# Reading the pages of keys and values two keys to a partition, pages in pairs over even and odd partitions

## Chip, core and metric

The kernel runs on one core of one Trainium2 chip. The metric is the device time of one launch in microseconds, lower is better.

## What is computed

One step of a one-layer decoder for a prompt (1024 tokens) and for 8 sampled sequences (8 new tokens each) that share all weights. Per layer: a projection, differential attention (4 heads of 128, two softmax maps a head) beside a gated recurrence, an output projection with LayerNorm, a feed-forward part that picks 16 of 16384 single-neuron experts for each of 8 retrieval heads, and a gated output. The change touches the attention of the sampled sequences only. Each has 4096 past keys and values in 32 pages of 128 keys, picked by a page table:

```python
past_k = cache_k[l][page_table].reshape(bd, past, ATTN_HEADS, 2, QK_DIM)
past_v = cache_v[l][page_table].reshape(bd, past, ATTN_HEADS, V_DIM)
s = jnp.einsum('bqhmd,bkhmd->bhmqk', q, k) * (QK_DIM ** -0.5)
p = jax.nn.softmax(jnp.where(mask, s, -jnp.inf), axis=-1)
w = p[:, :, 0] - lam * p[:, :, 1]
o = jnp.einsum('bhqk,bkhd->bqhd', w, v)
```

All is float32. A page of keys (or of values) is 128 rows of 512 floats, 256 KB, contiguous in HBM. Past keys are seen by every new token, so their order within the softmax and the weighted sum is free as long as keys and values have the same.

## The kernel before

The program has stages one after the other. The prompt's projection, recurrence and attention come first (to about 657 us of the span). Then comes a block of "slots" in which the 8 sampled sequences are attended one after the other, 32 slots each (`attend_pe`, `attend_act`, `attend_dve`), while the same engines also make the prompt's expert queries (line 1307), their scores (L1346) and the top-16 ranking, all in a fixed order of slots that is written out at build time. GpSimd in this block scatters the gates of chosen experts to HBM (`scatter_pool`, L1759), 384 indirect DMAs that accumulate single floats. After the sequences the block has a tail (hot gates, output projection of the samples, their queries), to about 1480 us. A barrier ends the block, and the last stage, all the expert work, begins with its gathers and dense loads.

For one sequence i the pages come in 16 groups of 4 (GP = 4, NG = 8): G 0 to 7 are keys, 8 to 15 values. The Sync engine (SP) runs `pages` (L1497): for each page it may wait in `page_free` until the buffer is free, reads the page's number from the page table in SBUF into a register (`value_load`, L1511), and issues one DMA of the page (L1513). Groups go in turn to NPB = 3 buffers `pg[...]` of 4 pages (two lie in w_room, the third in u), but for group 11, which has `late_pages`, a room that is free once the keys are done. `page_group` makes TensorE (PE) wait for all four DMAs of a group. SP has nothing else to do in this block than pages and a few small loads, so its order is that of the pages: after group 15 of one sequence follows group 0 of the next.

On PE, a key slot transposes two pages (`page_turn_pe`, L1538: 4 heads a page, into a PSUM bank that ACT copies out at L1548), and every second slot has the scores of a whole group (L1558). Slots 16 to 19 are the softmax over 4104 columns on DVE and ACT. In slots 20 to 31, weights (L1607) are turned and applied to the value groups (`values_pe`, L1629). `page_free` waits on the count of transposed pages (`ktp`) when a buffer held keys, and on the group's value matmuls (`pgfree`) when it held values. So SP can fetch value groups 8 to 11 while the keys and the softmax are worked on, and must wait before group 12 until the matmuls of group 8 are through.

Of the kernel before, what the change touches and what calls it, by code (L numbers as in the profile page):

```python
# [36 lines left out]
PAST, PAGE = 4096, 128  # L37
NPG = PAST // PAGE
# [43 lines left out]
def rows(dram, start, n):  # L82
    return dram[bass.ds(start, n), :]
# [1005 lines left out]
def peer(nc, a, o, maker, ident, cbase, smask, hmask, sel, g_row, qTs, kTs, mixS, x1_d, ffn_d, gate_d, hot_d, s_gz, wq, ring, s_wq):  # L1089
# [8 lines left out]
    GP = 4  # L1098
# [5 lines left out]
    with ExitStack() as ctx:  # L1104
# [147 lines left out]
        s = {n: sem("s_e_" + n) for n in names}  # L1252

        def wait(eng, sm, value):
            if value > 0:
                eng.wait_ge(sm, value)
# [229 lines left out]
        def turn_of(i, G):  # L1486
            return TURNS * i + (G if G < LATE_G else G - 1)

        def page_free(sp, at, n):
            i, r = at // TURNS, at % TURNS  # L1490
            if r < NG:
                sp.wait_ge(s["ktp"], i * NPG + r * GP + n + 1)
            elif n == 0:
                G = r if r < LATE_G else r + 1
                sp.wait_ge(s["pgfree"], i * NG + G - NG + 1)

        def pages(sp, i, between):  # L1497
            for G in range(2 * NG):
                between(G)
                at = turn_of(i, G)  # L1500
                dst, done = (late_pages, s_late) if G == LATE_G else (pg[at % NPB], s_pg[at % NPB])
                src = a["cache_k"] if G < NG else a["cache_v"]
                if G == NG:
                    wait(sp, s["O"], i)
                    sp.dma_start(vnew[:], rows(o["v_sample"], i * DS, DS)).then_inc(s["vn"], 16)
                if G == LATE_G:
                    sp.wait_ge(s["S"], i * (NG + 1) + NG)
                for n in range(GP):
                    if G != LATE_G and at >= NPB:
                        page_free(sp, at - NPB, n)  # L1510
                    page = sp.value_load(pt[0:1, bass.ds(i * NPG + (G % NG) * GP + n, 1)], min_val=0,  # L1511
                                         max_val=src.shape[0] // PAGE - 1)
                    sp.dma_start(dst[:, n, :], src[bass.ds(page * PAGE, PAGE), :]).then_inc(done, 16)  # L1513

        def page_group(pe, i, G):
            if G == LATE_G:
# [145 lines left out]
        while q < NQUAD:  # L1662
            x = max(QUAD_AT, default=MIXED + 1) + 1
            n = min(3 if x <= MIXED + 8 else 2, NQUAD - q)
# [10 lines left out]
        while step < NBAT * 2 * KC:  # L1675
            c = x % SEQ_SLOTS
            n = 3 if x < 5 or 16 <= c < 20 else 0 if c % 8 == 7 or c in (3, 11, 27) or x == 6 else 1
# [692 lines left out]
        with nc.Block() as block:  # L2370
            @block.sync
            def _(sp):
# [13 lines left out]
                for i in range(DB):  # L2386
                    pages(sp, i, rows_between if i == 0 else lambda G: None)
# [259 lines left out]
```

## Time and profile before

| | |
|---|---|
| median of 3 runs | 3601.15 us (3589.3 to 3601.79) |
| the profiled execution | 3599.13 us, its span 3597.4 us |
| mean granted TensorE clock | 0.969 of full speed |
| PE busy | 3386.9 us, 94% |
| GpSimd (POOL) busy | 2046.4 us, 57% |
| DVE busy | 2623.4 us, 73% |
| bytes moved | 1023.34 MB, mean 284 GB/s |
| page loads | 512 DMAs of 256 KB from SP (134 MB) |

The span is divided into 40 slices of 90 us. The slices 7 to 14 are the sampled sequences. In the rows below, a timeline row has start, length, engine, line, operation and count; its length runs from the start of the first to the end of the last of the merged instructions. SPq is SP's own sequence of instructions: a DMA's row there is its issue, not its transfer. Rows on one source line give the count and min/median/max of the duration in ns. In the DMA rows, the last number is the busy time of the packets as a share of 16 DMA engines over the stretch.

### The profile page before, as it was taken

How to read it: one execution, taken by the hardware profiler on the slowest of the kernel's cores; microseconds unless marked ns; L12 is line 12 of the kernel's file. 1: busy time of each engine (PE TensorE's matmuls, PEld its weight loads, DVE VectorE, ACT ScalarE, POOL GpSimd, SP SyncE). 2: the span in 40 equal slices, each digit the busy share in tenths (PEclk: the TensorE clock that was granted, in tenths of full speed). 3: DMA queues.
4: the chain of work that ended last, by engine and by line, in shares of the span. 5: the costliest groups of instructions: out<-in, count | busy, mean ns of one | idle time of the engine just before them, and what ended most of it. 6: DMA issues, size and time to landing. Idle time of an engine off the chain costs nothing.

```text
span 3597.4 us, 41304 instructions
## 1 busy us (share of the span) xinstructions
PE 3386.9 (94%) x12551; PEld 1758.9 (49%) x12551; DVE 2623.4 (73%) x5429; ACT 842.8 (23%) x1785; POOL 2046.4 (57%) x1620
## 2 busy tenths in 40 slices
PE   8999799899899987989999999999999999999887
PEld 5676464444444445644444444444444444444343
DVE  3444574377778875578887888887888788888884
ACT  2333560343344335311111111111111111111021
POOL 0000100068888888477777777776777677777540
PEclk9999899999999977999999999999999999999999
DMA  4000631578888885999999999999999999999961
GB/s 147 30 29 15 250 140 70 173 196 219 203 208 213 226 199 115 318 367 407 406 406 400 404 405 402 402 394 406 406 402 401 397 395 407 404 404 395 360 216 42
DMA packets 410615, 1023.34 MB, mean 284 GB/s; under 512 B 93965, under 2 KB 130030, under 8 KB 406834
## 3 DMA queue, kind: packets, MB, share of 16 engines
q0 software_dynamic: 221184, 604.27, 46.1%
q1 hardware_dynamic: 175138, 394.69, 31.5%
q10 hardware_dynamic: 14096, 22.02, 1.8%
q8 instruction: 90, 1.47, 0.2%
q14 instruction: 107, 0.88, 0.1%
HBM read 972.05 MB, written 48.77 MB: 284 GB/s over the span
## 4 chain that ended last, share of the span: by engine, by line
POOL 21%; DMA 19%; issue 9%; DVE 7%; PE 2%; ACT 0%; DVEq 0%; SPq 0%; ACTq 0%; POOLq 0%
DMA u<-in_peer_u,idx_all 18%; POOL v L2137 11%; POOL u L2129 10%; DVE u L2147 2%; DVE facc L2175 1%; PE e_b L2291 1%; DVE wq L2175 1%; PE e_b L2062 1%; DMA w_room<-x_scratch 1%; DVE k_room L2077 1%; PE e_b L2279 0%; DVE w_room L2361 0%; DVE ln_st L1060 0%; DVE w_room L1073 0%; DVE w_room L2332 0%
## 5 line engine op out<-in xcount | busy, mean ns | idle before, releaser
L2129 POOL DMA_INDIRECT u<-in_peer_u,idx_all x576 | 729.6, 1267 | 406.0 <-DVE act L2147 253.5
L2062 PE MATMUL e_b<-w_room,e_room 128*128 128x512 f32 x2048 | 909.7, 597 | 22.6 <-DVE k_room L2077 11.8
L2147 DVE CUSTOM_DVE_ANT_0 u<-u,xb 128x1024 f32<-128x1024 f32 x576 | 705.8, 1226 | 296.9 <-DMA u<-in_peer_u,idx_all 263.1
L2030 PE MATMUL e_b<-wq 128*128 128x512 f32 x2048 | 900.6, 593 | 0.0
L2137 POOL DMA_INDIRECT v<-in_peer_v,idx_all x576 | 686.9, 1193 | 215.5 <-issue 177.5
L1759 POOL DMA_INDIRECT gate_scratch<-e_room,slot_of x384 | 603.8, 1573 | 202.0 <-issue 121.7
L2062 PEld LDWEIGHTS e_b<-w_room,e_room 128*128 128x128 f32 x2048 | 391.8, 192 | 520.8 <-issue 494.8
L2030 PEld LDWEIGHTS e_b<-wq 128*128 128x128 f32 x2048 | 379.6, 190 | 429.3 <-issue 429.3
L2175 DVE SCALAR_TENSOR_TENSOR facc<-v,w,facc 128x1024 f32<-128x1024 f32 x317 | 406.8, 1283 | 1.4
L2175 DVE SCALAR_TENSOR_TENSOR wq<-v,w,wq 128x1024 f32<-128x1024 f32 x254 | 325.9, 1283 | 0.5
L2023 ACT ACTIVATE wq<-e_b 128x512 f32<-128x512 f32 x256 | 140.4, 594 | 734.8 <-PE e_b L2016 519.9
L2036 ACT ACTIVATE wq<-e_b 128x512 f32<-128x512 f32 x128 | 76.4, 597 | 747.0 <-PE e_b L2030 595.6
L812 POOL MEMSET qz<- 128x1024 f32 x1 | 1.0, 951 | 376.8 <-POOLq L110 376.8
L445 PE MATMUL p_bank<-w_in,wq 128*128 128x512 f32 (+1 forms) x432 | 186.9, 592 | 0.0
L2077 DVE TENSOR_TENSOR k_room<-k_room,e_b 128x512 f32<-128x512 f32 x248 | 158.6, 679 | 8.5 <-PE e_b L2062 8.5
L2016 PEld LDWEIGHTS e_b<-ident,wq 128*128 128x128 f32 x1024 | 121.0, 142 | 72.6 <-issue 72.6
L1548 ACT ACTIVATE w_room<-e_b 128x512 f32<-128x512 f32 x256 | 139.6, 596 | 59.0 <-PE e_b L1538 44.5
L1307 PE MATMUL e_b<-wq 128*128 128x512 f32 x256 | 137.6, 648 | 12.2 <-PEq L110 11.3
L2291 PE MATMUL e_b<-wq,e_room 128*128 128x512 f32 (+1 forms) x288 | 132.0, 614 | 14.0 <-DVE w_room L2351 9.0
L2016 PE MATMUL e_b<-ident,wq 128*128 128x128 f32 x1024 | 134.4, 275 | 5.6 <-PEq L2370 5.6
L439 PE MATMUL p_bank<-wq,w_in 128*128 128x128 f32 (+1 forms) x1152 | 133.0, 279 | 0.9 <-issue 0.9
L439 PEld LDWEIGHTS p_bank<-wq,w_in 128*128 128x128 f32 x1152 | 132.2, 195 | 1.3 <-issue 1.3
(382 smaller groups left out, 3575.0 us busy)
## 6 DMA issues: line engine op xcount, KB each, us to landing
wq<-in_peer_u SPq DMA_DIRECT2D x128, 512.0 KB
w_room<-in_peer_v SPq DMA_DIRECT2D x128, 512.0 KB
w_room<-in_cache_k SPq DMA_DIRECT2D x192, 256.0 KB
w_room<-in_cache_v SPq DMA_DIRECT2D x160, 256.0 KB
gate_scratch<-zeros SPq DMA_DIRECT2D x24, 1024.0 KB, 26.8
u<-in_cache_v SPq DMA_DIRECT2D x96, 256.0 KB
wq<-gate_scratch SPq DMA_DIRECT2D x96, 256.0 KB
u<-in_cache_k SPq DMA_DIRECT2D x64, 256.0 KB
```

The source lines that it names most:

```text
L439: last = pe.matmul(bank[:, c * P:c * P + R], w_in[:, k, col + c * P:col + c * P + P], xT[:, k, 0:R], start=(k == 0), stop=(k == KC - 1))
L445: last = pe.matmul(bank[0:R, :], xT[:, k, 0:R], w_in[:, k, col:col + AW], start=(k == 0), stop=(k == KC - 1))
L1759: pool.indirect_dma_start(gate_d[m].rearrange("e (t o) -> (e t) o", o=1), bass.IndirectOffsetOnAxis(ap=slot_of[:, m, h, j:j + 1], axis=0), ...
L2016: last = pe.transpose(TQ[r][:, k * P:k * P + P], Ud[c % NUD][:, at:at + P], ident[:])
L2030: last = pe.matmul(AQ[c % 2][:, 0:DT], UT[c % 2][:, k, :], x1Td[:, k, :], start=(k == 0), stop=(k == KC - 1))
L2062: last = pe.matmul(OQ[i % 2][b][:], WT[n % 2][:, c, m * P:m * P + P], Vd[(4 * n + c) % NVD][:, b * 512:b * 512 + 512], start=(c == 0), sto ...
L2077: dve.tensor_tensor(part, part, OQ[i % 2][b][:], ALU.add).then_inc(s["dadd"], 1)
L2129: pool.indirect_dma_start(u[x % NU], None, a["peer_u"], bass.IndirectOffsetOnAxis(ap=idx_all[:, t, h, j:j + 1], axis=0)).then_inc(s_u[x % ...
L2137: pool.indirect_dma_start(v[y % NV], None, a["peer_v"], bass.IndirectOffsetOnAxis(ap=idx_all[:, t, h, j:j + 1], axis=0)).then_inc(s_v[y % ...
L2147: dve.tensor_tensor_reduce(u[x % NU], u[x % NU], xb[t % 2][:], 1.0, 0.0, ALU.mult, ALU.add, act16[k % 2][:, j:j + 1]).then_inc(s["ufree"], 1)
L2175: dve.scalar_tensor_tensor(out=dst, in0=v[y % NV], scalar=w, in1=dst, op0=ALU.mult, op1=ALU.add).then_inc(s["vfree"], 1)
L2291: last = pe.matmul(Z[h][0:R, :], x2T[q % 2][:, k, 0:R], wg[:, k, h * 512:h * 512 + 512], start=(k == 0), stop=(k == KC - 1))
```

## The change

Each page's DMA writes 64 partitions instead of 128, with 4 KB (two keys) into each: the even pages of a group go to the even partitions, the odd ones to the odd partitions, and each pair of pages fills the two places `pair` and `pair + 1` of the tile. The bytes, the count of the DMAs, and all that the other engines do stay as they are. Slot 0 of a pair now has every second key of both pages and slot 1 the others, for keys and values alike. Since a page now touches the places of both pages of a pair, its wait on a buffer that held keys is for both transposed pages.

```diff
         def page_free(sp, at, n):
             i, r = at // TURNS, at % TURNS
             if r < NG:
-                sp.wait_ge(s["ktp"], i * NPG + r * GP + n + 1)
+                sp.wait_ge(s["ktp"], i * NPG + r * GP + n // 2 * 2 + 2)
             elif n == 0:
                 G = r if r < LATE_G else r + 1
                 sp.wait_ge(s["pgfree"], i * NG + G - NG + 1)
@@
                     page = sp.value_load(pt[0:1, bass.ds(i * NPG + (G % NG) * GP + n, 1)], min_val=0,
                                          max_val=src.shape[0] // PAGE - 1)
-                    sp.dma_start(dst[:, n, :], src[bass.ds(page * PAGE, PAGE), :]).then_inc(done, 16)
+                    pair = n // 2 * 2
+                    sp.dma_start(dst[n % 2::2, pair:pair + 2, :],
+                                 src[bass.ds(page * PAGE, PAGE), :].rearrange("(p two) c -> p two c", two=2)
+                                 ).then_inc(done, 16)
```

## Rows read from the trace of the kernel before

**Rows 1.** Busy time by stretches: the sampled sequences after the first.

```profile
760.00:1357.00 597.00, 538.65 (x2995) 276.81 (x2998) 454.37 (x1782) 241.09 (x491) 498.03 (x318) 0.94 0.86 213
```

**Rows 2.** PE's transposes of the key pages, line 1538: idle before them.

```profile
  DMA w_room<-in_cache_k: 42.9, 34
```

**Rows 3.** SP's instructions for a page, lines 1511 and 1513, from 1176 to 1213 us.

```profile
L1511 SPq TENSOR_LOAD <-pt x33: 57/267/278, 1176.7 to 1212.9; - x33
...
L1513 SPq DMA_DIRECT2D w_room<-in_cache_k x21: 13/333/584, 1180.7 to 1212.5; - x21
```

**Rows 4.** Timeline of SP: groups 12 to 15 and 0 to 7.

```profile
1162.82 3.88 SPq L1513 DMA_DIRECT2D u<-in_cache_v  x4
1167.49 8.05 SPq L1513 DMA_DIRECT2D w_room<-in_cache_v  x8
1176.32 3.62 SPq L1513 DMA_DIRECT2D u<-in_cache_v  x4
1180.72 8.38 SPq L1513 DMA_DIRECT2D w_room<-in_cache_k  x8
...
1212.50 3.71 SPq L1513 DMA_DIRECT2D w_room<-in_cache_k  x4
```

**Rows 5.** Timeline of PE: transposes that begin groups 0, 3, 4 and 7.

```profile
1186.84 1.09 PE L1538 MATMUL e_b<-ident,w_room 128*128 128x128 f32 x8 [1.04 <-DMA w_room<-in_cache_k]
...
1201.71 1.09 PE L1538 MATMUL e_b<-ident,w_room 128*128 128x128 f32 x8
...
1206.11 1.09 PE L1538 MATMUL e_b<-ident,w_room 128*128 128x128 f32 x8
...
1221.14 1.09 PE L1538 MATMUL e_b<-ident,w_room 128*128 128x128 f32 x8
```

**Rows 6.** What SP waited for between 760 and 1357 us: total, times, longest.

```profile
SPq L1511 <- PE e_b L1629: 80.8, 13, 13.7
```

**Rows 7.** Group 7 of the second and last sequence: its issue, its first transpose.

```profile
791.02 5.12 SPq L1513 DMA_DIRECT2D w_room<-in_cache_k  x5
...
799.65 1.09 PE L1538 MATMUL e_b<-ident,w_room 128*128 128x128 f32 x8
...
1292.48 3.68 SPq L1513 DMA_DIRECT2D w_room<-in_cache_k  x4
...
1304.76 1.09 PE L1538 MATMUL e_b<-ident,w_room 128*128 128x128 f32 x8
```

**Rows 8.** SP's issue of DMAs of 128 rows (prompt) and 64 rows (sample), by line.

```profile
L376 SPq DMA_DIRECT2D out_k_prompt<-wq x8: 346/346/408, 51.6 to 330.8; - x8
L376 SPq DMA_DIRECT2D out_k_sample<-wq x1: 537/537/537, 370.5 to 370.5; - x1
...
L2229 SPq DMA_DIRECT2D out_y_prompt<-w_room x8: 332/333/344, 3427.2 to 3574.8; - x8
L2229 SPq DMA_DIRECT2D out_y_sample<-w_room x1: 493/493/493, 3592.1 to 3592.1; - x1
...
L2181 SPq DMA_DIRECT2D xb<-x_scratch x4: 433/437/606, 1474.5 to 2362.1; - x4
L2184 SPq DMA_DIRECT2D xb<-x_scratch x2: 457/527/597, 2785.5 to 2786.0; - x2
```

**Rows 9.** SP's issue of DMAs of 64 partitions by 4 pieces of 256 B.

```profile
L370 SPq DMA_DIRECT2D wab<-in_rg_wa x2: 1237/1530/1822, 29.1 to 30.4; - x2
```

**Rows 10.** DMA queues in four stretches: 1190 to 1226, 2000 to 2100, 3593 to 3595, 3575.5 to 3577.5 us.

```profile
q1 hardware_dynamic: 4512, 8.20, 75.8%
q0 software_dynamic: 2751, 0.01, 15.8%
...
q0 software_dynamic: 8506, 30.99, 77.9%
...
q1 hardware_dynamic: 80, 0.26, 62.7%
...
q1 hardware_dynamic: 144, 0.52, 65.6%
```

**Rows 11.** GpSimd's scatters of the gates, line 1759, and the block's end.

```profile
L1759 POOL DMA_INDIRECT gate_scratch<-e_room,slot_of x384: 1543/1547/2582, 736.5 to 1460.8; - x192
...
1483.26 1.94 PE L2016 MATMUL e_b<-ident,wq 128*128 128x128 f32 x8 [5.58 <-PEq L2370]
```

## The prediction

> **What bounds the kernel now.** I first read the busy time by stretches, because the change works only between about 657 and 1357 us. There PE is busy 538.65 of 597 us and the DMA engines 0.86 of the time at 213 GB/s [rows 1]. Both look full. The waits say which is late: before its key transposes PE's weight loads stood 42.9 us, 34 times, until a page landed [rows 2]. So pages come late in part of the groups, and the question is what delays them: their transfer, or their issue.
>
> The timeline of SP answers that. From group 15 of one sequence to the start of group 7 of the next, 8 groups or 32 pages, SP takes 1212.50 - 1176.32 = 36.18 us, 1.13 us a page, with hardly a gap, and the four issues of a group alone take 3.6 to 3.9 us [rows 4]. A page is a chain of instructions on SP: a load of the page's number (median 267 ns), the register arithmetic, and the DMA's issue, 333 ns [rows 3]. In all 597 us SP waited 80.8 us, 13 times, and that was for value matmuls, before groups 12 and later [rows 6]. It waits for nothing the rest of the time: it is the rate of issue, 256 KB in 1.13 us or 232 GB/s, that the DMA engines show.
>
> PE is nearly as slow. When it has its pages, a key group takes 1206.11 - 1201.71 = 4.40 us; SP needs 4.52 us. At group 0 PE waits 1.04 us for the page; SP's last issue for it ended at 1184.3 (second half of the row of 8 at 1180.72), 2.5 us before the first transpose at 1186.84. I take 2.7 us, about the mean of several such groups, as the time from the end of a group's issue to its earliest use. At group 7 the issue ends at 1212.50 + 3.71 = 1216.21 and the transposes start at 1221.14, 4.9 us later, so there the pages have 2.2 us to spare [rows 4, 5].
>
> **The change part by part.** The waits on pairs: page 0 of a group now waits for two transposed pages in place of one, page 2 for four in place of three. SP issues into a buffer three groups after its last use (group 3 is issued from 1194.30, while group 0 was transposed from 1186.84), so what it waits for is past; the waits before groups 12 and later are unchanged. Zero, and if that cover is gone one half-group of PE, 2 us, once a group.
>
> The transfer: 128 rows of 2 KB become 64 of 4 KB. Now q1 moved 8.20 MB in 36 us at a share of 75.8%: 0.758 x 36 x 16 = 437 us for 4004 rows of 2 KB, 109 ns each beside the scatters. In the expert stage rows of 4 KB cost 0.779 x 100 x 16 / 7566 = 165 ns [rows 10]. A page has 8 rows of 2 KB to each engine, 0.87 us, and then 4 of 4 KB, 0.66 us: 0.2 us less a page at most, below the 1.13 us of the issue either way. Since the transfers already finish sooner than SP issues, a group gains only at its last page: 0.2 us off the 2.7, seven times, 1.4 us. It could also be dearer, see the rivals. I take zero.
>
> The issue: no row shows a DMA with stride 2 in the partitions, nor a page's DMA with 64 rows. The nearest are the DMAs of 64 rows by 2 or 4 KB on the same queue [rows 8]. Storing the samples' keys took 537 ns where the prompt's 128 rows took 346, their output 493 where the prompt's took 333, and loading them 457 and 597 where 128 rows took 433 at least and 437 in the median. The load pair needs care: an issue after a wait is cheaper than one straight behind another, and 457 was the first after a wait, 597 directly behind it. Against like kinds the differences are 191, 160 and 597 - 437 = 160 ns; 457 against the 333 of a page, which is issued after register work, gives 124. I take 155 ns: 333 becomes about 490, and a page costs SP 1.13 + 0.155 = 1.285 us. The bounds are -80 ns (an issue cannot well be cheaper than the smallest DMAs, some 250 ns) and +904 ns (64 partitions with four pieces each, 1237 ns [rows 9], if the pair of keys stays two pieces).
>
> The Trainium skill has a rule that speaks against this sign. "Perfetto Trace Analysis", section "What "DMA-bound" means", says that where the issuing sequencer is solid with DMA work, large descriptors are what matter. That would make the issue cheaper here, with half the descriptors. Rows 8 disagree: 64 rows of 4 KB take longer than 128 of the same length. By the rule the sum would be that of the second rival.
>
> The sum: which pages of SP are on the path? SP waits before group 12 (80.8 us in 13 waits), so whatever the prefetch of groups 8 to 11 loses is taken out of that wait: 16 of 64 pages are free. From there on SP runs without a stop to group 7 of the next sequence. In four of the seven passages from one sequence to the next it starts at group 12 (48 pages), in three it stops again before group 15, because the values are read at half the clock or the matmuls are late, and starts there (36 pages). That makes 4 x 48 + 3 x 36 = 300 pages, and 300 x 0.155 = 46.5 us. Off that goes what the pages have to spare at group 7. Over the seven passages the time from the end of group 7's issue to its use is 3.5, 4.4, 3.8, 6.2, 4.6, 4.9 and 8.6 us; the first is 799.65 - (791.02 + 5.12), the last 1304.76 - (1292.48 + 3.68) [rows 7]. Less 2.7 each, the sum is 17.1 us. The first sequence has 8 to 13 us of such room and the last values have 6, so they add nothing. The result is 46.5 - 17.1 = +29 us.
>
> What is late next: the softmax starts when the keys are done, so it moves with them, and with it the values. GpSimd's scatters end at 1460.8 + 1.5 us and the next stage starts at 1483.3 behind PE's tail [rows 11]; a longer block is not covered by them, as GpSimd is done even earlier. All 29 us reach the end. On the profiled execution that is 3599.1 + 29 = 3628 us, on the median of the runs (2 us above it) 3630 us.
>
> **The rivals.** (1) The issue is not dearer: the 64-row DMAs of rows 8 are single ones, before or after other work, and the extra may belong to that. For it: there are few of them. Against it: stores and loads, after a wait or behind one another, all show it. Then SP keeps its pace and the time is 3600, down to 3598 with the smaller last transfer.
>
> (2) Faster: pages are held up by their transfer more than I read, and the longer rows relieve it. DMA engines are busy 0.758 + 0.158 = 0.92 in the key stretch [rows 10]. A page's 0.2 us less, or an issue cheaper by up to 80 ns, decides once SP's page falls under PE's 4.40 / 4 = 1.10 us; from there PE is the bound, and no more is to be had than the waits at groups 15, 0 and 1, about 1 + 1 + 0.4 us a sequence, 7 x 2.4 = 17 us; all the idle of rows 2 is 43. That gives 3584 us.
>
> (3) The transfer becomes the bound. A store of 64 adjacent partitions took 0.627 x 2 x 16 / 64 = 0.313 us a row of 4 KB, one of 128 partitions 0.656 x 2 x 16 / 128 = 0.164 [rows 10]. If rows into every second partition were to take 0.313, a page would hold each engine 4 x 0.313 = 1.25 us and the scatters' 0.16 on top, 1.43 us a page. It decides from 1.285 us on. 300 x (1.43 - 1.13) - 17.1 = 73 us: 3674. "SBUF — State Buffer" of the Trainium skill, section "Door 1: The DMA port swizzle (why `[64,N]` ≈ `[32,N]`)", says that partitions 0 to 63 reach half of the 16 ports; the two stores agree with it. Every second partition of all 128 would reach all the ports by its mapping, which is why I give this rival little.
>
> (4) The pair is not merged into one piece of 4 KB, or the stride throws the issue onto a slow path: 300 x 0.904 - 17.1 = +254 us, 3855. The source and the destination are both contiguous over the pair, so I hold it for unlikely.
>
> To any slower case a lower clock may be added: PE's mean granted clock is 0.94 in the stretch, and more waiting could put the softmax and values of more sequences at half speed, some 7 us each.
>
> **How the numbers follow.** Forecast, the issue dearer by 124 to 191 ns: 300 x 0.124 - 17.1 = +20 to 300 x 0.191 - 17.1 = +40, so 3621 to 3641 with 3630 the likeliest: chance 0.62. Rival 1: 0.20, 3600. Rival 2: 0.06, 3584. Rival 3: 0.07, 3674. Rival 4: 0.05, 3855. A measurement of this kernel can tell about 0.5%, 18 us, from no change: below 3583 is faster, above 3619 slower. Rival 2 and nothing else can be faster, 0.05; same is rival 1 and the low edge of the forecast, 0.20 + 0.06 and 0.01 of rival 2, so 0.27; slower 0.68. The range reaches from rival 1 with its runs' scatter (3589 to 3602) to rival 3 with some slow clock, 3590 to 3695; out of it are rivals 2 and 4 and a part of 3.
>
> **What would show it.** Right: SP's issue of a page near 490 ns with its number load unchanged, a pace of SP of 1.26 to 1.30 us a page from group 12 to group 7, PE waiting at every key group, key groups 5.1 us apart, q1's mean row near 165 ns to 220 ns, GpSimd's idle time the same. Wrong: an issue of 333 ns (rival 1), PE waiting for nothing at groups 0 and 1 (rival 2), 4 KB rows of 300 ns and DMA share near 1 (rival 3), an issue above 1 us (rival 4). If the issue is dearer and the time is not, PE had more room than the 17 us that I give it.

## The result and the profile after

The changed kernel takes 3621.43 us in the median of 5 runs (3619.32 to 3623.05), the kernel before 3601.79 us beside it. The ratio is 1.0058 with a 95% interval of 1.0034 to 1.0082: about 20 us slower. One of the five runs of the kernel before took 3682.46 us, 2.6% above the fastest of them; it is left out of the ratio. The profiled execution has a span of 3621.3 us against 3597.4, so 23.9 us more in the two traces.

SP's instructions for a page, the stretch of [rows 3] read again (min/median/max in ns):

```profile
L1511 SPq TENSOR_LOAD <-pt x27: 263/269/276, 1178.3 to 1211.8; - x27
...
L1514 SPq DMA_DIRECT2D w_room<-in_cache_k x8: 482/483/507, 1199.6 to 1208.7; - x8
```

The load of the page's number is as it was, the issue went from 333 to 483 ns, and SP did 27 pages in the window in which it had done 33.

SP's timeline from group 14 (the second half of the first row of 8) of one sequence on, which answers to [rows 4]:

```profile
1184.48 9.28 SPq L1514 DMA_DIRECT2D w_room<-in_cache_v  x8
1194.55 4.24 SPq L1514 DMA_DIRECT2D u<-in_cache_v  x4
1199.58 9.62 SPq L1514 DMA_DIRECT2D w_room<-in_cache_k  x8
1210.00 4.24 SPq L1514 DMA_DIRECT2D u<-in_cache_k  x4
1215.03 9.74 SPq L1514 DMA_DIRECT2D w_room<-in_cache_k  x8
```

Group 15 starts at 1194.55, group 0 at 1199.58: 5.03 us a group without a gap, 1.26 us a page. From group 15 to group 7 the mean over the seven passages is 1.279 us a page; in the kernel before it was 1.131.

What SP waited for between 760 and 1381 us, beside [rows 6]:

```profile
SPq L1511 <- PE e_b L1632: 37.3, 10, 9.2
SPq L1511 <- PE e_b L1541: 8.1, 31, 0.4
```

SP's room before the value groups shrank from 80.8 to 37.3 us. Of the difference, 7 x 16 x 0.148 = 17 us is what the prefetch of groups 8 to 11 lost unseen, and 15 us is the lead over PE that SP lost in the keys: from the end of group 7's issue to its use, the seven passages had 36.0 us in sum and now have 21.4.

PE at the turn from the last value group to the next sequence's keys (timeline), and what its key transposes waited for (by source line, as in [rows 2]):

```profile
1201.66 1.85 PE L1632 MATMUL e_b<-u,w_room 128*32 128x512 f32 x8 [2.54 <-DMA u<-in_cache_v]
...
1206.56 1.09 PE L1541 MATMUL e_b<-ident,w_room 128*128 128x128 f32 x8 [0.90 <-DMA w_room<-in_cache_k]
```

```profile
  DMA w_room<-in_cache_k: 88.5, 59
```

PE now waits 2.54 us for group 15 and 0.90 more at group 0, and the sum of its weight loads' and matmuls' waits for keys in w_room rose from 42.9 to 88.5 us. The stretch as a whole beside [rows 1]:

```profile
760.00:1357.00 597.00, 523.77 (x2889) 269.65 (x2888) 431.70 (x1693) 239.27 (x484) 500.70 (x316) 0.94 0.85 204
```

The same 597 us have 524 us of PE's work in place of 539, the clock is the same 0.94, and the DMA engines are still busy 0.85 of the time while they move 204 GB/s in place of 213. This window ends earlier in the work of the changed kernel, though. Its stretch of the same work ends 24 us later:

```profile
760.00:1381.00 621.00, 545.21 (x2980) 281.53 (x2983) 452.75 (x1772) 241.07 (x491) 521.04 (x328) 0.92 0.85 204
```

Over the same work the mean granted clock went from 0.94 to 0.92, and PE is busy 545.2 us in place of 538.7. From the end of the block the traces run alike:

```profile
1507.54 1.73 PE L2019 MATMUL e_b<-ident,wq 128*128 128x128 f32 x7 [5.66 <-PEq L2373]
```

1507.5 against the 1483.3 of [rows 11] is 24.2 us, the whole difference of the spans. Split by phase, from the first uses of the groups in both traces (keys: from group 0 to group 7; softmax: from group 7 to group 8; values: from group 8 to group 15; turn: from group 15 to the next group 0): the keys of the last seven sequences take 254.7 us in place of 241.3 (+13.4), the values of the first seven 174.5 in place of 169.9 (+4.6), the seven turns from values to keys 34.9 in place of 24.4 (+10.5), the seven softmaxes 152.7 in place of 155.8 (-3.1), and the first sequence starts and goes 1.5 us quicker.

### The profile page after: what moved, and what is told of

Same layout as the page of the kernel before. It is cut to its first block, busy times and chain, and to the rows that moved or that the text cites. A ratio compares the mean times of both kernels' runs of the same rounds, so it can differ in the third digit from the quotient of the medians.

```text
span 3621.3 us, 41304 instructions
## 1 busy us (share of the span) xinstructions
PE 3393.0 (94%) x12551; PEld 1764.7 (49%) x12551; DVE 2623.6 (72%) x5429; ACT 841.0 (23%) x1785; POOL 2056.0 (57%) x1620
## 4 chain that ended last, share of the span: by engine, by line
DMA 21%; POOL 20%; issue 8%; DVE 6%; PE 2%; ACT 0%; DVEq 0%; SPq 0%; ACTq 0%; POOLq 0%
DMA u<-in_peer_u,idx_all 20%; POOL v L2140 10%; POOL u L2132 10%; DVE u L2150 2%; DVE facc L2178 1%; PE e_b L2294 1%; DMA w_room<-x_scratch 1%; PE e_b L2065 1%; DVE k_room L2080 0%; PE e_b L2282 0%; DVE wq L2178 0%; DVE w_room L2364 0%; DVE ln_st L1060 0%; DVE w_room L1073 0%; DVE w_room L2335 0%
## 5 line engine op out<-in xcount | busy, mean ns | idle before, releaser
L2132 POOL DMA_INDIRECT u<-in_peer_u,idx_all x576 | 719.5, 1249 | 427.5 <-DVE act L2150 257.5
L2140 POOL DMA_INDIRECT v<-in_peer_v,idx_all x576 | 699.8, 1215 | 214.1 <-issue 176.4
L1307 PE MATMUL e_b<-wq 128*128 128x512 f32 x256 | 140.6, 661 | 11.9 <-PEq L110 11.1
L1541 PE MATMUL e_b<-ident,w_room 128*128 128x128 f32 x768 | 109.9, 288 | 36.1 <-DMA w_room<-in_cache_k 28.3
L1541 PEld LDWEIGHTS e_b<-ident,w_room 128*128 128x128 f32 x768 | 89.4, 147 | 101.1 <-DMA w_room<-in_cache_k 60.1
```

Source lines behind the costliest of these rows:

```text
L1541: last = pe.transpose(KB[c % 2][:, h * P:h * P + P], src[:, n, h * VD:h * VD + VD], ident[:])
L2132: pool.indirect_dma_start(u[x % NU], None, a["peer_u"], bass.IndirectOffsetOnAxis(ap=idx_all[:, t, h, j:j + 1], axis=0)).then_inc(s_u[x % ...
L2140: pool.indirect_dma_start(v[y % NV], None, a["peer_v"], bass.IndirectOffsetOnAxis(ap=idx_all[:, t, h, j:j + 1], axis=0)).then_inc(s_v[y % ...
```

## The experiments

Theory: where pages come late, they are late for SP's chain of instructions for a page, and the change made one of them 150 ns longer. Rival: the pages are late for their transfer or landing, and the new pattern in SBUF or the longer wait on pairs is what costs. All were timed beside the kernel before. Its median was 3595.49 us beside the two kernels with one load of numbers, the delay in all groups and the halves, and 3599.75 beside the other four; ratios and differences are to those. In the code below, `max_val=...)` stands for the rest of the call.

### Taking the load of page numbers off SP, with 128 and with 64 rows

```diff
+                sp.reg_load(regs, pt[0:1, bass.ds(i * NPG + (G % NG) * GP, GP)])
                 for n in range(GP):
                     if G != LATE_G and at >= NPB:
                         page_free(sp, at - NPB, n)
-                    page = sp.value_load(pt[0:1, bass.ds(i * NPG + (G % NG) * GP + n, 1)], min_val=0, max_val=...)
+                    page = sp.snap(regs[n], min_val=0, max_val=src.shape[0] // PAGE - 1)
```

> The kernel before (128 rows of 2 KB a page), but SP reads the numbers of the four pages of a group with one load into four registers in place of one load a page; transfers, order and waits stay. By my theory the key stretch is bound by SP's chain of instructions a page: it falls from 1.11 us to about 0.7 us, below PE's 1.10 us, PE becomes the bound, and the waits at groups 15, 0 and 1 go: 10 to 20 us less, 3582 to 3592 us, with SP waiting for transposes before most key pages. By the rival, that pages are late for their transfer, the pages land as late as before: within 5 us of 3602.

Measured: 3588.07 us (3584.64 to 3594.39), ratio 0.9983 (0.9973 to 0.9992), 7 us less. The direction came as expected, the gain is under the 10 us that were named. SP now waits for key transposes 101 times (waits of SP between 760 and 1357 us), before about every second page of groups 4 to 10 and not, as expected, before most key pages; PE almost never waits for a key page (line 1538, idle before it):

```profile
SPq L1512 <- PE e_b L1629: 154.5, 39, 17.6
SPq L1512 <- PE e_b L1538: 111.4, 101, 5.5
```

```profile
  DMA w_room<-in_cache_k: 7.3, 3
```

So the pages were late for their issue, and with that gone PE's own work is the bound. It also beats both kernels. By phases in the traces, the keys of the last seven sequences take 241.3 us here and 241.3 in the kernel before: from group 0 to group 7 PE, not SP, already set the pace there. What SP's shorter chain saves lies in the turns (16.7 us in place of 24.4) and the values (166.8 in place of 169.9). The changed kernel differs in just this: at 1.279 us a page SP needs 35.8 us for the 28 pages from group 0 to group 7, where PE needs 34.5, and falls behind within the keys too.

> The changed kernel (64 rows of 4 KB a page) with the same single load for four pages. By my theory the 150 ns more of an issue cost time only because SP was the bound: SP falls from 1.26 us a page to about 0.85 us, below PE's 1.10 us, and the time is that of the 128-row kernel with single loads within 5 us. By the rival, that the 64-row form lost its time in transfer or landing, the loss stays: about 20 us above that kernel.

Measured: 3589.23 us (3583.29 to 3601.25), ratio 0.9978 (0.9966 to 0.9991). Between the 64-row and the 128-row form there is no difference left (1.2 us), though the issue of a page still costs 475 ns in one and 333 in the other. The 64-row form costs nothing once SP is out of the way, nor do the longer rows bring anything. This alone could also mean that PE's bound hides a slower transfer; the next run rules that out as the source of the 20 us.

### The same time added to SP without any change to the transfers

```diff
+                    if n == 3:
+                        again = sp.value_load(pt[0:1, bass.ds(i * NPG + (G % NG) * GP + n, 1)], min_val=0, max_val=...)
+                        page = (page + again) // 2
                     sp.dma_start(dst[:, n, :], src[bass.ds(page * PAGE, PAGE), :]).then_inc(done, 16)
```

> The kernel before, 128 rows a page, with SP reading the number of every fourth page twice (the mean of both is used, so the result is the same): about 0.55 to 0.65 us more on SP a group, which is what the 64-row issue adds (4 x 0.15), and nothing else changed. By my theory it loses what the change loses, 17 to 25 us: 3618 to 3627 us. By the rival, that the change loses in the transfers, it loses less than 5 us.

Measured: 3620.26 us (3617.63 to 3621.99), ratio 1.0067 (1.0053 to 1.0081), 24.8 us more. SP's pace is 1.281 us a page from group 15 to group 7, the changed kernel's 1.279, and the loss is the same within the intervals: SP's time alone is enough for all of it. What its key transposes waited for:

```profile
  DMA w_room<-in_cache_k: 72.6, 50
```

### The same delay only where SP runs ahead

The condition is `if n == 3 and NG <= G <= LATE_G`, that is groups 8 to 11.

> The kernel before with the second read of a page number (about 0.6 us on SP a group) only in groups 8 to 11 of each sequence, whose pages SP fetches ahead and after which it waits 8 to 14 us for value matmuls. By my theory these 16 of 64 pages are off the path: no change, within 5 us of the kernel before. If every page of SP counted, a quarter of what the delay in all groups costs, 6 us, and more if a later landing of the first value pages hurts.

Measured: 3597.64 us (3592.98 to 3605.92), ratio 0.9994 (0.9981 to 1.0008): nothing. The 16 pages of the prefetch are off the path.

### Twice the delay

The condition is `if n % 2`.

> The kernel before with the second read of the number in every second page: about 1.2 us a group in place of 0.6. The first 0.6 us cost 25 us (300 pages on the path by 0.15 us, less what the pages had to spare). By my count of 300 pages nothing is left to spare, so the second 0.6 us a group must cost the full 300 x 0.15 = 45 us or a bit more, 70 us over the kernel before. If only the key pages counted (224), 34 us more, and if it were linear from zero, 25 us more.

Measured: 3658.29 us (3657.09 to 3662.08), ratio 1.0161 (1.0139 to 1.0184), 58.5 us more than the kernel before, so the second step cost 33.7 us after 24.8 for the first. It is not linear from zero, but it is also not the 45 us of my count. SP's pace went to 1.425 us a page, 0.144 more, so 300 pages are 43 us. The total, 33.7 us, is what was named for the case that only the key pages count (34 us). The phases of the two traces do not bear that case out: from the single to the double delay the keys of the last seven sequences cost 24.6 us more, the values 11.9 and the turns 4.9, together 41.4, near the 43 of 300 pages. The softmaxes gave 6.5 us back (148.3 us in place of 154.9). Of this, 3 us is that DVE starts the row maximum sooner after the last scores: with the single delay it is still at its ranking work then in the third and fourth sequence (2.4 and 1.6 us until it starts), with the double one in none of the last seven (0.6 us in each). The rest, less 1.6 us that the last scores came later, lies between DVE's last softmax instruction and the first value matmul, 5.3 us: in the third sequence this takes 7.9 us at a mean granted clock of 0.54 with the single delay and 4.4 us at 1.00 with the double one. So the count of 300 pages stands by the phases; as a forecast of the total, 70 us, it failed, because it held the softmaxes fixed.

What SP waited for shows the end of the room:

```profile
SPq L1511 <- PE e_b L1633: 7.2, 4, 3.3
```

### The new wait alone

```diff
-                sp.wait_ge(s["ktp"], i * NPG + r * GP + n + 1)
+                sp.wait_ge(s["ktp"], i * NPG + r * GP + n // 2 * 2 + 2)
```

> The kernel before with the changed wait alone: a page into a buffer that held keys waits for both transposed pages of its pair. SP issues into a buffer some 4 us or more after its transposes, so nothing is waited for: within 4 us of the kernel before. A rival: the pairs' waits hold SP in the stretch between keys and softmax or at the turn of a sequence, and are a part of the 20 us.

Measured: 3603.3 us (3588.74 to 3610.15), ratio 1.0005 (0.999 to 1.002). SP's pace is 1.130 us a page, as before. SP's waits for key transposes between 760 and 1357 us, in the kernel before and then in this one:

```profile
SPq L1511 <- PE e_b L1538: 4.0, 15, 0.5
```

```profile
SPq L1511 <- PE e_b L1538: 10.7, 41, 0.5
```

So something is waited for, 6.7 us more over seven sequences and never over 0.5 us at a time, but it costs nothing that can be measured in the whole.

### Which partitions

```diff
-                    sp.dma_start(dst[n % 2::2, pair:pair + 2, :],
+                    sp.dma_start(dst[n % 2 * 64:n % 2 * 64 + 64, pair:pair + 2, :],
```

> The changed kernel with the pages of a pair in the lower and upper 64 partitions in place of the even and odd ones: 64 rows of 4 KB as before, adjacent. The issue should cost the same 483 ns. If adjacent partitions reach half as many ways into SBUF, as the stores of 313 and 164 ns a row suggest, a page holds each engine about 4 x 0.31 + 0.17 = 1.4 us or more, over the 1.26 us of the issue, and the time is 3640 to 3680 us with rows of 300 ns and more. If the partitions don't matter, 3621 within 5 us and rows of 225 ns.

Measured: 3626.86 us (3622.43 to 3631.02), ratio 1.0085 (1.007 to 1.01): 31.4 us more than the kernel before, where the changed kernel had 20 and the added delay 24.8. The issue is 477 ns. SP's pace is 1.277 us a page, that of the added delay (1.281), beside which it was timed; so the loss beyond SP's is there, but 3626.86 - 3620.26 = 6.6 us, not 20 to 60, and the runs of the two do not overlap. DMA queues from 1206 to 1242 us, the changed kernel and then this one:

```profile
q1 hardware_dynamic: 2206, 7.25, 69.9%
```

```profile
q1 hardware_dynamic: 2245, 7.36, 74.9%
```

0.699 x 36 x 16 / 1770 rows (7.25 MB in rows of 4 KB) is 227 ns a row with the pages in every second partition; 0.749 x 36 x 16 / 1797 is 240 ns in adjacent ones. The time from the end of group 0's issue to its first use is 3.3 to 4.2 us over the eight sequences, where the changed kernel has 2.7 to 3.0. The 313 ns that the single store showed do not come back: here a load of the lower half is in flight beside one of the upper half. That this is why the price is small was not tested.

### Fewer, longer rows

```diff
-                sp.wait_ge(s["ktp"], i * NPG + r * GP + n // 2 * 2 + 2)
+                sp.wait_ge(s["ktp"], i * NPG + r * GP + GP)
...
-                    sp.dma_start(dst[n % 2::2, pair:pair + 2, :],
-                                 src[bass.ds(page * PAGE, PAGE), :].rearrange("(p two) c -> p two c", two=2)
+                    sp.dma_start(dst[n::GP],
+                                 src[bass.ds(page * PAGE, PAGE), :].rearrange("(p four) c -> p four c", four=GP)
```

> Four keys to a partition: a page is 32 rows of 8 KB, page n of a group in the partitions n, n + 4, and so on, and waits for all four transposed pages of its buffer. Asks what sets the price of an issue. If it is that 128 rows are a cheap special case and all else costs the same, the issue is about 480 ns and the time 3616 to 3622 on the chip where the kernel before has 3595. If the issue goes by rows, it is cheaper than 480 ns, near 400, and the time 3600 to 3610. If fewer rows cost still more, over 550 ns and over 3635 us.

Measured: 3623.4 us (3619.85 to 3628.24), ratio 1.0065 (1.0044 to 1.0086), 23.6 us more, and this is the issue (source line, min/median/max ns):

```profile
L1513 SPq DMA_DIRECT2D u<-in_cache_v x8: 480/481/504, 1183.8 to 1203.0; - x8
```

32 rows of 8 KB cost 481 ns, 64 rows in steps of two 483, 64 adjacent rows 477, 128 rows 333. Among these page loads the price is the same at 64 and at 32 rows, whatever their step or length; 128 rows are a cheap case. Why was not tested.

## Why the prediction was right

**The bound.** That SP's chain of instructions, not the transfer, holds the pages back was read from its gapless timeline and its few waits. Shortening the chain (7 us less, PE's waits for w_room keys from 42.9 to 7.3 us) and lengthening it (24.8 us more) with the transfers untouched both show it. Two readings were loose: outside the 80.8 us SP did wait, 4.0 us for key transposes and 0.9 for scores, and the issue that ended at 1184.3 us lies in the first half of its row of 8. Neither changes the sum.

**The issue.** Foretold 155 ns more, from the few DMAs of 64 rows in [rows 8]; measured 150. The like pairs of those rows were good guides, although none had a stride in the partitions: stride 2 and adjacent rows differ by 6 ns.

**The waits on pairs.** Foretold zero, measured 1.0005 (0.999 to 1.002). That what SP waits for is always past is not so (41 short waits in place of 15), but they do not show in the time.

**The transfer.** Taken at zero within 0.2 us a page less. [rows 10] gave 109 ns a row of 2 KB, 218 for 4 KB, and the changed kernel has 227. The 165 ns of the expert stage, where no scatters run, were the wrong row for an upper bound on the gain: beside the scatters a longer row is no cheaper by the byte. It cost the sum nothing, as the value taken was zero; but the sign of 165 to 220 ns for the mean row was missed by 7 ns. The rule on large descriptors in the Trainium skill ("Perfetto Trace Analysis", "What "DMA-bound" means") did not hold for this queue: SP was solid with page work, and half the descriptors made it slower. Its condition, a sequencer track that is solid with DMA slices, was met only in part: the DMA instruction is 333 of the 1131 ns of a page.

**The sum.** Foretold +29 us, measured +20 in the medians and +23.9 in the two traces. The 3621.43 us lie at the very edge of the 3621 to 3641 of the likeliest case: the mechanism held, the size was too high. In the traces, what the sum was made for came out: the pace rose by 0.148 us, 300 x 0.148 = 44 us, and keys, values and turns together cost 13.4 + 4.6 + 10.5 = 28.5 us more, so the pages had about 16 us to spare where 17.1 was taken. What the sum had wrong is a term that it put at nothing: the softmaxes were to move with the keys unchanged, or to get longer by the clock, and they got 3.1 us shorter; the first sequence gave 1.5 us more. Of the 3.1 us, 2.4 lie before DVE's row maximum: the last scores of the fourth sequence come 1.5 us sooner after its group 7, and DVE, which has less ranking work left by then, starts the maximum 1.0 us sooner over the seven. The other 4 us between traces and medians are not explained by any phase; runs of one kernel differ by more.

Slow spells did come, but elsewhere: in the kernel before, the mean granted clock is 1.00 in all seven turns from values to keys, in the changed kernel it is 0.67, 0.57, 0.65 and 0.68 in the last four, where PE now stands idle. They cost little there, since PE waits for SP anyway: these four turns take 4.9 to 5.3 us, the first three 4.8 to 4.9. A slow spell there:

```profile
1120.83 1.97 PE L1541 MATMUL e_b<-ident,w_room 128*128 128x128 f32 x8 [1.59 <-DMA w_room<-in_cache_k]
```

The eight transposes that take 1.09 us elsewhere took 1.97 behind a wait of 1.59 us, with a mean granted clock of 0.53 from 1116 to 1127 us: that is at 1.2 GHz, half of 2.4.

**The rivals.** An issue that is not dearer (0.20) fell by the 483 ns. The faster case (0.06) did not come, and the gain with SP out of the way, 7 us, is under its ceiling of 17. The transfer as the bound (0.07) does not occur with every second partition; in adjacent ones it costs 6.6 us, not 73. "SBUF — State Buffer" of the Trainium skill, "Door 1: The DMA port swizzle (why `[64,N]` ≈ `[32,N]`)", by which partitions 0 to 63 reach half of the ports, agrees in direction, since every second partition was cheaper than one half; but with loads into both halves in turn a row took 240 ns, not the 313 of the single store into one half. The unmerged pair (0.05) did not happen: the issue is 483 ns, not 1237, and the packets of the pages are of 4096 B.

## What to carry to other kernels

A DMA share of 0.9 and late pages do not say that the transfers are late: look at the issuing queue first, and where it runs without a gap, count its instructions per DMA (number load, register arithmetic, issue) against the time in which the consumer uses one. There a longer row is no help, a form whose issue is dearer is a loss, and one load for several registers is a gain. Off the stretch where the queue is late, the same extra instructions cost nothing. And a delay on one engine gives others time to catch up: count what they were behind with before adding a delay to the total.

## What the runs showed of the hardware that I had not expected

An issue from SP of a 256 KB page costs 333 ns at 128 rows and 477 to 483 ns at 64 or 32. One load of four registers from SBUF takes 302 ns where a load of one takes 267 to 269. And rows of 4 KB beside the scatters of single floats take 227 ns in the mean, more than two of 2 KB (218), although in the median of the packets between 760 and 1350 us it is 159 ns against 2 x 84 = 168.
